# Winograd block sums in more pairs of a long product, and in two further products

### What does this kernel compute?

```python
# first block: hidden width 4096 ("f1" is h2 @ w_ff1, "f2" is the long product with w_ff2)
h2 = rms_norm(x, norm2_g[l])
x = x + jnp.square(jax.nn.relu(h2 @ w_ff1[l])) @ w_ff2[l]
...
# second part, two layers, hidden width 2816 ("fg", "fu" and the down product "fd")
h = jax.nn.silu(x @ w_gate) * (x @ w_up)
x = layer_norm(ALPHA * x + h @ w_down, ln_ffn_g, ln_ffn_b)
```

### What was edited?

- The long product has sums in eight of its 13 pairs (2, 3, 5, 6, 8, 9, 11, 12) instead of six (every second one), so that some pairs with sums follow each other directly.
- Each of the two down products (11 units per column half) now has six pairs of both column halves, and three of them (2, 3, 5) use the seven products of sums. VectorE makes the token sums in the gate and up chunks 2, 3 and 5, and in pairs 2 to 5 the weight sums and all low halves; ten folds into `X` take in the scale `ALPHA` and come ahead of the layer norm.
- The buffer of split weight sums is freed in two halves: TensorE signals after the products of the first two sums and after those of the last two.
- In the `f1` stage the refinement of the root mean square (`half_variance`, `refine_columns` and two small products) is done ahead of chunk 7 instead of chunk 2.
- Scratch buffers lie elsewhere (`wsum` in `f1q`; `hsum`, `hShi`, `hSlo` beside the feed-forward buffers).

```diff
-MIXED = 13
-SUMS = (2, 4, 6, 8, 10, 12)
+MIXED = {"f2": 13, "fd0": 6, "fd1": 6}
+SUMS = {"f2": (2, 3, 5, 6, 8, 9, 11, 12), "fd0": (2, 3, 5), "fd1": (2, 3, 5)}
...
-            g.append((f"fd{i}_{c}", f"w_down{i}", KF2, c * W, W, "T"))
+            g.append((f"fd{i}_{c}", f"w_down{i}", KF2, c * W, W, "M"))
...
-                if u in own_lows:
+                if any(u in own for own in own_lows.values()):
                     continue
...
-            def sum_highs(s):
-
-                if s == 0:
-                    act.wait_ge(S["w_used"], landed(f"f1_{DFF // HW - 1}"))
-                else:
-                    act.wait_ge(S["u_used"], s)
-                for half in range(2):
-                    act.wait_ge(S["u_sum"], 2 * s + half + 1)
-                    fn(wshi[:, 2 * half:2 * half + 2, :], wsum[:, 2 * half:2 * half + 2, :], ACT.Copy)\
+            def sum_highs(stage, s):
+
+                g, wsum = SUM_FIRST[stage] + s, sums_of[stage][0]
+                if s == 0:
+                    act.wait_ge(S["w_used"], landed(tokens_free[stage]))
+                for part in range(2):
+                    if s:
+                        act.wait_ge(S["u_used"], 2 * g - 1 + part)
+                    act.wait_ge(S["u_sum"], 2 * g + part + 1)
+                    fn(wshi[:, 2 * part:2 * part + 2, :], wsum[:, 2 * part:2 * part + 2, :], ACT.Copy)\
                         .then_inc(S["u_hi"], 1)
...
-                if c == 2:
+                if c == 7:
                     v.wait_ge(S["rstd"], 2)
                     link(half_variance(0, NT, ss[:, 0:NT], D, 1e-6))
...
+                    made = token_sums(f"fd{i}", c, hm) if c in SUMS[f"fd{i}"] else None
                     V.tensor_tensor(Hlo[:, 2 * c:2 * c + 2, :], hm, Hhi[:, 2 * c:2 * c + 2, :].bitcast(F32),
                                     ALU.subtract).then_inc(S["h_lo"], 1)
+                    if made:
+                        split_sums(*made)
+                mixed_lows(f"fd{i}")
                 if i == 1:
                     v.wait_ge(S["x7_b"], 2)
+
+                def scaled_fold(t, c, bank):
+
+                    x = X[:, t, c * W:(c + 1) * W]
+                    return V.scalar_tensor_tensor(out=x, in0=x, scalar=1.0 if bank else ALPHA, in1=pm[:, bank, :],
+                                                  op0=ALU.mult, op1=ALU.subtract if c else ALU.add)
+                link(fold(scaled_fold))
...
                 three(pm[:, 3, :], *sum_side(1), wshi[:, 0, :], wslo[:, 0, :], opens, ends)
-                three(pm[:, 2, :], *sum_side(0), wshi[:, 1, :], wslo[:, 1, :], opens, ends)
-                pe.wait_ge(S["u_lo"], 2 * s + 2)
+                three(pm[:, 2, :], *sum_side(0), wshi[:, 1, :], wslo[:, 1, :], opens, ends).then_inc(S["u_used"], 1)
+                pe.wait_ge(S["u_lo"], 2 * g + 2)
...
-                product(f"fd{i}_0", Hhi, Hlo, ready=lambda j: (S["h_lo"], n * i + j + 1))
-                product(f"fd{i}_1", Hhi, Hlo, 0, KF2 // UK - APART - 1)
+                mixed_pairs(f"fd{i}", Hhi, Hlo, lambda p: (S["h_lo"], n * i + p + 1))
+                product(f"fd{i}_1", Hhi, Hlo, MIXED[f"fd{i}"], KF2 // UK - APART - 1)
```

More of the change, by code:

```diff
@@ L61 @@
 STEP = {"T": UK, "F": UK, "B": 2 * UK}
-MIXED = 13
-SUMS = (2, 4, 6, 8, 10, 12)
+MIXED = {"f2": 13, "fd0": 6, "fd1": 6}
+SUMS = {"f2": (2, 3, 5, 6, 8, 9, 11, 12), "fd0": (2, 3, 5), "fd1": (2, 3, 5)}
+SUM_FIRST = {"f2": 0, "fd0": len(SUMS["f2"]), "fd1": len(SUMS["f2"]) + len(SUMS["fd0"])}
 PARTIAL = ("aq0a", "aka", "mo0a", "mo1a", "ao0a", "ao1a", "ao0b", "ao1b")
@@ L150, in gemm_plan @@
         if mode == "M":
+            mixed = MIXED[name[:-2]]
             if c0 == 0:
-                units += [(w, UK * p, UK, col, W) for p in range(MIXED) for col in (0, W)]
-            units += [(w, UK * p, UK, c0, W) for p in range(MIXED, kt // UK)]
+                units += [(w, UK * p, UK, col, W) for p in range(mixed) for col in (0, W)]
+            units += [(w, UK * p, UK, c0, W) for p in range(mixed, kt // UK)]
             left[n % 2] += 1
@@ L375, in build @@
         f1q = sb("f1q", [P, NT, D], where=m2)
[L376 to L379, removed]
+        fShi = sb("fShi", [P, len(SUMS["f2"]), 4, P], F32R, m2)
+        fSlo = sb("fSlo", [P, len(SUMS["f2"]), 4, P], F32R, m2)
         m2.close()
@@ L420, in build @@
         pwt = sb("pwt", [P, 2, NT, W], where=m4)
+        hsum = sb("hsum", [P, 4, BANK], where=m4)
+        hShi = sb("hShi", [P, len(SUMS["fd0"]), 4, P], F32R, m4)
+        hSlo = sb("hSlo", [P, len(SUMS["fd0"]), 4, P], F32R, m4)
         m4.close()
@@ L474, in build @@
             s_acc s_eac s_xe s_st s_stc s_yo s_yod b_row b_e0 b_e b_m b_y b_yd y_ss y_n c_out c_hi c_lo
-            u_sum u_hi u_lo u_used f1_s ln_in ln_sum ln_rs xh h_x h_g h_hi h_lo a_kd g_x g_s x_end t_half x7_t x7_f x7_c x7_b q_in act_seq dve_seq out_done""".split()
+            u_sum u_hi u_lo u_used x_sum ln_in ln_sum ln_rs xh h_x h_g h_hi h_lo a_kd g_x g_s x_end t_half x7_t x7_f x7_c x7_b q_in act_seq dve_seq out_done""".split()
         S = {n: sem(n) for n in names}
@@ L497, in build, with pair_units @@
         wshi, wslo = (XT[:, i].rearrange("p k t -> p (k t)").rearrange("p (j n) -> p j n", n=BANK) for i in range(2))
-        def pair_units(p):
-            at = chunks["f2_0"][2] - (DFF // P // UK - MIXED) - 2 * MIXED + 2 * p
+        f1sum = f1q[:].rearrange("p t d -> p (t d)").rearrange("p (j n) -> p j n", n=BANK)
+        sums_of = {"f2": (f1sum, fShi, fSlo), "fd0": (hsum, hShi, hSlo), "fd1": (hsum, hShi, hSlo)}
+        tokens_free = {"f2": f"f1_{DFF // HW - 1}", "fd0": f"fu0_{DFF2 // HW - 1}", "fd1": f"fu1_{DFF2 // HW - 1}"}
+        def pair_units(stage, p):
+            _, first, end, _, _, _, _ = chunks[f"{stage}_0"]
+            at = end - (end - first - MIXED[stage]) - 2 * MIXED[stage] + 2 * p
             return at, at + 1
-        own_lows = range(pair_units(SUMS[0])[0], pair_units(MIXED)[0])
-        sum_high_at = {pair_units(p)[1] + 1: s for s, p in enumerate(SUMS)}
-        sum_pairs = {pair_units(p)[1]: s for s, p in enumerate(SUMS)}
+        own_lows = {stage: range(pair_units(stage, SUMS[stage][0])[0], pair_units(stage, MIXED[stage])[0])
+                    for stage in MIXED}
+        sum_rights = {pair_units(stage, p)[1]: (stage, s) for stage in MIXED for s, p in enumerate(SUMS[stage])}
         def landed(name):
@@ L627, in _ @@
                     nc.gpsimd.tensor_tensor(X[:, t, :], X[:, t, :], lnr[:, 1, :], ALU.add).then_inc(S["x7_b"], 1)
-                if u in own_lows:
+                if any(u in own for own in own_lows.values()):
                     continue
-                if u == own_lows[-1] + 1:
+                if u - 1 in [own[-1] for own in own_lows.values()]:
                     pool.wait_ge(S["w_lo"], u)
@@ L663, in high_halves @@
                         act.wait_ge(S["w_used"], u - SPLIT + 1)
-                    if u in sum_pairs:
+                    if u in sum_rights:
                         fn(piece(whi, u)[:, 1, :], piece(raw, u)[:, 1, :], ACT.Copy).then_inc(S["w_hi"], 1)
@@ L668, in high_halves @@
                     split[0] += 1
-                    if u in sum_high_at:
-                        sum_highs(sum_high_at[u])
-            def sum_highs(s):
+                    if u - 1 in sum_rights:
+                        sum_highs(*sum_rights[u - 1])
+            def sum_highs(stage, s):
+                g, wsum = SUM_FIRST[stage] + s, sums_of[stage][0]
                 if s == 0:
-                    act.wait_ge(S["w_used"], landed(f"f1_{DFF // HW - 1}"))
-                else:
-                    act.wait_ge(S["u_used"], s)
-                for half in range(2):
-                    act.wait_ge(S["u_sum"], 2 * s + half + 1)
-                    fn(wshi[:, 2 * half:2 * half + 2, :], wsum[:, 2 * half:2 * half + 2, :], ACT.Copy)\
+                    act.wait_ge(S["w_used"], landed(tokens_free[stage]))
[4 more added lines that the diff above has]
+                    fn(wshi[:, 2 * part:2 * part + 2, :], wsum[:, 2 * part:2 * part + 2, :], ACT.Copy)\
                         .then_inc(S["u_hi"], 1)
@@ L1662, in _, with token_sums @@
             turn("x2", XThi, XTlo, lambda f: acol("norm2_g", f), first=2)
+            def token_sums(stage, c, bank):
+                s = SUMS[stage].index(c)
+                _, hi, lo = sums_of[stage]
+                t4 = bank.rearrange("p f t -> p (f t)").rearrange("p (j t) -> p j t", t=P)
+                s4 = pm[:, s % 2, :].rearrange("p (j t) -> p j t", t=P)
+                spare = f1r if stage == "f2" else sg
+                a11, a21, s2 = spare[:, 0, 0:P], spare[:, 0, P:2 * P], spare[:, 1, 0:P]
+                link(V.tensor_copy(spare[:, 0, :], bank[:, 0, :]))
+                link(V.tensor_tensor(s4[:, 0:2, :], t4[:, 0:4:3, :], a21.unsqueeze(1).to_broadcast([P, 2, P]),
+                                     ALU.subtract))
+                for o in (s2, s4[:, 2, :]):
```

(106 more changed lines are left out.)

### Where does the old version spend its time?

How to read it: one execution, slowest core, us unless ns; L and a number is a source line. 1 busy time by engine, 2 the same in 40 slices (tenths; PEclk the granted TensorE clock), 3 DMA queues, 4 the chain that set the end, 5 groups by cost and what they waited for, 6 DMA issues and landing times.

```text
span 1218.7 us, 18391 instructions
## 1 busy us (share of the span) xinstructions
PE 1209.5 (99%) x7391; PEld 1048.8 (86%) x7391; DVE 583.0 (48%) x1019; ACT 666.7 (55%) x899; POOL 896.8 (74%) x389
## 2 busy tenths in 40 slices
PE   9999999999999999999999999999999999999998
PEld 8987888888888888899999888888889878888887
DVE  6847546330356688546662254331053673334025
ACT  6873757655457665446544464444356666444433
POOL 7977468659868810868589788889867548998974
PEclk9999999999999999999999999999999999999999
DMA  9755355537746666646466766666648445676652
GB/s 302 210 162 173 105 154 161 150 103 220 210 123 180 199 209 201 199 129 183 130 175 217 255 192 190 191 189 198 199 127 281 136 120 170 191 203 185 208 166 70
DMA packets 147771, 218.32 MB, mean 179 GB/s; under 512 B 9392, under 2 KB 79591, under 8 KB 147687
## 3 DMA queue, kind: packets, MB, share of 16 engines
q1 hardware_dynamic: 144295, 209.92, 57.1%
q10 hardware_dynamic: 3392, 7.23, 1.7%
HBM read 216.08 MB, written 1.05 MB: 178 GB/s over the span
## 4 chain that ended last, share of the span: by engine, by line
PE 97%; DVE 1%; ACT 1%; DMA 0%; issue 0%; SPq 0%; DVEq 0%; ACTq 0%
PE acc L2237 17%; PE acc L2274 10%; PE acc L2275 10%; PE acc L2276 10%; PE acc L2244 9%; PE pm L2290 5%; PE acc L2281 4%; PE acc L2283 4%; PE acc L2284 4%; PE acc L2203 2%; PE acc L2204 2%; PE acc L2205 2%; PE acc L2709 1%; PE acc L2708 1%; PE acc L2452 1%; PE acc L2710 1%
## 5 line engine op out<-in xcount | busy, mean ns | idle before, releaser
L633 POOL TENSOR_TENSOR wlo<-raw,whi 128x1024 fp32r<-128x1024 f32 (+4 forms) x382 | 891.6, 2367 | 309.4 <-ACT whi L647 253.8
L647 ACT ACTIVATE whi<-raw 128x1024 fp32r<-128x1024 f32 (+4 forms) x404 | 405.9, 1029 | 249.4 <-PE acc L2276 96.7
L2237 PE MATMUL acc<-XT,whi 128*128 128x512 f32 x960 | 230.1, 391 | 2.9 <-DVE f1r L1675 2.7
L2237 PEld LDWEIGHTS acc<-XT,whi 128*128 128x128 f32 x960 | 176.2, 188 | 38.1 <-DVE f1r L1675 3.1
L2244 PEld LDWEIGHTS acc<-XT,wlo 128*128 128x128 f32 x960 | 123.3, 191 | 4.8
L2244 PE MATMUL acc<-XT,wlo 128*128 128x256 f32 x960 | 124.8, 283 | 0.0
L2274 PE MATMUL acc<-whi,XT 128*128 128x512 f32 (+4 forms) x296 | 112.6, 380 | 0.1
L2281 PE MATMUL acc<-XT,whi 128*128 128x256 f32 x392 | 111.9, 285 | 0.0
L2283 PE MATMUL acc<-XT,whi 128*128 128x256 f32 x392 | 110.9, 283 | 0.0
L2284 PE MATMUL acc<-XT,wlo 128*128 128x256 f32 x392 | 110.9, 283 | 0.0
L2275 PE MATMUL acc<-wlo,XT 128*128 128x512 f32 (+4 forms) x296 | 110.0, 372 | 0.0
(11 more groups left out here) (493 smaller groups left out, 2140.1 us busy)
## 6 DMA issues: line engine op xcount, KB each, us to landing
raw<-in_w_in SPq DMA_DIRECT2D x68, 512.0 KB, 3.9
raw<-in_w_ff SPq DMA_DIRECT2D x64, 512.0 KB, 3.8
raw<-in_w_gate SPq DMA_DIRECT2D x44, 512.0 KB, 3.9
raw<-in_w_up SPq DMA_DIRECT2D x44, 512.0 KB, 3.8
raw<-in_w_down SPq DMA_DIRECT2D x44, 512.0 KB, 3.9
raw<-in_w_in_mix SPq DMA_DIRECT2D x36, 512.0 KB, 3.7
raw<-in_w_branch SPq DMA_DIRECT2D x16, 512.0 KB, 3.8
raw<-in_w_out_mix SPq DMA_DIRECT2D x16, 512.0 KB, 3.4
```

Of the source, the lines that this page charges most:

```text
L633: nc.gpsimd.tensor_tensor(piece(wlo, u), piece(raw, u), piece(whi, u).bitcast(F32), ALU.subtract).then_inc(S["w_lo"], 1)
L647: return nc.scalar.activation(out_, in_, func, **k)
L2237: T.matmul(acc[:, n % 2, f, :], piece(whi, u)[:, i, f * P:(f + 1) * P], XT[:, :, k, :], start=k == 0, stop=False)
```

### How long did it take before?

| what | value |
|---|---|
| time, median of 3 runs | 1220.47 us (1220.22 to 1220.79) |
| the profiled execution's own time | 1220.47 us |
| its span in the trace | 1218.7 us |
| TensorE matmul busy | 1209.5 us (99%), 7391 matmuls |
| VectorE busy | 583.0 us (48%) |
| ScalarE busy | 666.7 us (55%) |
| GpSimd busy | 896.8 us (74%) |
| granted TensorE clock | full in all 40 slices |
| first matmul of the long product | 428.0 us |
| first matmul of its first unit after the pairs | 495.2 us |
| first matmul of the first down product | 832.5 us |

### Faster or slower?

Run time stayed within half a per cent, up by 0.25%.

The changed kernel takes 1223.71 us (median of 11 runs, 1223.52 to 1225.76) against 1220.47 us before: a ratio of 1.0025, 95% interval 1.0016 to 1.0034. It is slower by 3.2 us, though TensorE does 24 matmuls fewer (7367 for 7391) and is busy 1207.2 us for 1209.5. The span of the profiled execution grew from 1218.7 to 1221.7 us.

A forecast was written before the change was run, and what follows sets the result against it. TensorE was taken to bound the kernel everywhere, at the full clock. Down products -4.0, long product -0.8 and `f1` +1.3 sum to -3.5 us from 1220.47: 1217.0 us, range 1214.8 to 1219.2.

The forecast's parts named there:

- 4.0 us gained in the down products: Two down products: six block products saved at 0.67 us each, no wait for VectorE expected, so all 4.0 us kept.
- 0.8 us gained in the long product: Long product: two block products save 1.3 us; VectorE becomes the limit, so no more than about 0.8 us is kept.
- 1.3 us lost in `f1`: `f1`: TensorE's waits on `f1r` grow from 2.7 us to about 4, adding 1.3 us.
- TensorE's chunk in `f1`: `f1`: TensorE takes 5.9 us per chunk, against VectorE's 7.04 with token sums and 3.93 without.
- some 4.5: `f1`: the accumulators allow some 4.5 us of delay.
- The root's new place: `f1`, chunk 7: root costs VectorE perhaps 6 us at once; with chunks 8 and 9 behind it, waits reach about 4.
- The clock: Whole kernel: TensorE was taken to run at the full clock everywhere; no loss from the clock was given.
- 64.5 us after the start of the product: Long product: VectorE needs 60.4 us from 432.1, to 492.5; TensorE alone 64.5 us from 428.0, also to 492.5.
- three pairs with sums, with two plain pairs as a lead: Down products: two plain pairs (10.8 us) as lead, only three with sums; no wait, folds end well before layer norm.
- The way in which, by the prediction, the time could end slower: Long-product handshakes cost 0.5 us in eight pairs, `f1` loses 3, down products' low halves late: about 1223 us; slower 0.06.

### Why was the prediction wrong?

The prediction was 1217.0 us, from 4.0 us gained in the down products, 0.8 us gained in the long product and 1.3 us lost in `f1`. Measured were 1223.7 us, from 2.2 us gained in the down products, 2.2 us lost in the long product and 3.2 us lost in `f1`.

The main cause of the slower time is the step from six to eight pairs with sums in the long product. It saves TensorE 6 matmuls, 1.4 us, and makes VectorE the limit of two stages, in `f1` together with ScalarE, for which it waits. With six pairs, and all the rest of the change kept, the kernel took 1215.2 us; with eight it took 1223.7: 8.5 us, of which the trace puts 5.8 in `f1` (78.6 to 84.4 us) and 2.7 in the long product (66.7 to 69.4). With the root put back at chunk 2 the same step cost 8.2 us (1217.7 to 1225.9). Among the eight pairs are neighbours, among the six none; no run took the number and the neighbourhood apart.

- **TensorE's chunk in `f1` was mis-sized; this is the first failed step.** The prediction set VectorE's step for a chunk of `f1` (7.04 us with token sums, 3.93 without) against TensorE's, which it took from busy times: "TensorE's chunk takes 16 x (0.240 + 0.130) = 5.9 us". The two groups of 16 matmuls in a chunk overlap, though. In `f1` they are busy 3.82 and 2.08 us, 5.90 in sum, but the next chunk starts 3.65 + 1.91 = 5.57 us after this one. So a chunk with token sums puts VectorE 7.04 - 5.57 = 1.47 us behind, not 1.1, and a plain one gives back 1.64, not 2.0; two of the former and one of the latter lose 1.3 us where the prediction had 0.2. This adds up over chunks 2 to 12, in which all eight chunks with sums lie. From the moving out of chunk 2 to that of chunk 13 (353.87 to 425.34 us) VectorE takes 8 x 7.04 + 3 x 3.93 + 3.3 for the root = 71.4 us. TensorE needs 11 x 5.57 = 61.2 us there, and the two accumulators gave 4.0 us in hand (the prediction had some 4.5): 6.3 us are missing, and `f1` took 6.4 us more than the 77.9 us of its 14 chunks from chunk 2 on. With six pairs VectorE's sum for the same chunks is 6 x 7.04 + 5 x 3.93 + 2.9 = 64.8 us, which fits under 61.2 + 4.0 = 65.2; that kernel shows one wait of 0.4 us.
- **VectorE's steps are not all work.** Each chunk's step holds 1.91 us in which VectorE waits for ScalarE's high half; it was busy 54.5 of the 84.3 us of `f1`. What is too long there is the chain of the two engines, not VectorE's operations alone. No run tried to put other work of VectorE into these waits.
- **The root's new place was taken for part of the cost; it is a gain.** The refinement of the root mean square now comes ahead of chunk 7 instead of chunk 2. The prediction had TensorE's waits in `f1` grow from 2.7 to about 4 us because the root meets a backlog at chunk 7. The waits did become 4.3 us, but that the number was met is luck: `f1` lost 3.2 us, with 1.7 us more in a slow block behind the long wait, and against the root at chunk 2 the new place gained 2.5 us with six pairs and 2.2 us with eight. A likely reason is in the traces, though no run shows it alone: with eight pairs the root took VectorE 5.5 us at chunk 2 and 3.3 at chunk 7, as its small operations met GpSimd's subtractions for longer at chunk 2 (last section).
- **The clock was left out.** In `f1` TensorE's one long wait, 3.55 us behind the root, was followed by a stretch at 1.2 GHz in which 16 matmuls took 5.36 us instead of 3.65, 1.7 us longer. This is no term of the net loss, as far as the runs show. After that wait VectorE waits in `f1` only for ScalarE and never for TensorE, and TensorE waits for VectorE once more near the end, 0.75 us. With less work for VectorE in the long product the same 16 matmuls took 1.2 us longer still, and `f1` ended only 0.2 us later; with the root at chunk 2 the clock stayed full and `f1` was 2.2 us longer. VectorE's chain sets the end of the stage, so what TensorE loses to the clock it would mostly have waited anyway.
- **The long product: the mechanism was named, the size was off.** "VectorE has become the limit, so I keep no more than about 0.8 of the 1.3 us." VectorE was the limit: with 0.6 us less work for it in each pair with sums, this stage went from 69.4 to 66.6 us and the kernel from 1223.7 to 1221.1. But the prediction let VectorE end 64.5 us after the start of the product (492.5 - 428.0), and it ended 67.9 us after it (431.06 to 498.94). Its start was 4.65 us behind TensorE's instead of 4.1, since the backlog from `f1` was carried over. Its step for three pairs was 15.8 us instead of 15.7. And its last two subtractions took 4.56 us instead of 2.35, as GpSimd resumed at that moment; they took 4.56 us with six pairs too, and 6.17 in the kernel before, but there TensorE did not wait for them. Of these 3.4 us more, 0.55 are the start, 2.2 the collision, and the rest longer steps. TensorE's own time was short as well: 143 matmuls in 32.0 us count those cut by the edges of the stretch, and with 0.2267 us from start to start instead of 0.224 its 288 matmuls take 65.3 us, not 64.5.
- **The down products: "all 4.0 us are kept" was too much.** 2.2 us were. In the pairs TensorE does 9 matmuls fewer in each product, which is 2.0 us, and in the first of them the stretch up to the last four units is 1.8 us shorter, 46.3 to 44.5. But in both products TensorE then waits for a low half, which costs 0.67 us each. While VectorE makes the low halves of four pairs, GpSimd stands still for 24.8 us. It resumes without a lead and needs 27.87 / 11 = 2.53 us for a unit, little less than TensorE's 12 x 0.2267 = 2.72, so the lead is not rebuilt when the last units are read one token tile at a time, in half that time. This is read from the traces; no run gave GpSimd its lead back. The timelines of GpSimd and then TensorE in the first down product:

```profile
862.62 27.87 POOL L640 TENSOR_TENSOR wlo<-raw,whi 128x1024 fp32r<-128x1024 f32 x11 [24.78 <-DVE wlo L1698]
```

```profile
888.20 0.50 PE L2239 MATMUL acc<-whi,Hhi 128*128 128x512 f32 x1 [0.43 <-POOL wlo L640]
```

What held: three pairs with sums, with two plain pairs as a lead, do not make TensorE wait for VectorE there, and the folds end before the layer norm needs them. The way in which, by the prediction, the time could end slower had the right total (1223 us) and mostly the right places: `f1` did lose 3 us, and low halves did come late in both down products. In the long product the loss came from VectorE's work and not from handshakes.

### What carries over to other kernels?

Before trading matmuls for work on a second engine, add up that engine's steps, its waits for a third engine included, over the stretch in which the new work lies, and compare the sum with TensorE's time there. Here 64.8 us against 65.2 hid and 71.4 did not, and a saving of 1.4 us on TensorE made the kernel 8.5 us slower. The busy times of two groups of matmuls that follow each other overlap, so their sum is longer than the step: read two neighbouring starts in that stage's timeline. When work is handed from one engine to another for a while, look also at the hand-back: the engine that stood still returns without its lead, and in the same microseconds it may slow the one that is just finishing.

### What did the runs show of the hardware?

GpSimd's subtractions held up VectorE operations that are tiny by themselves. At chunk 7 the first operation of the root, on 128x2 elements, took 2.04 us, from 384.56 to 386.60. GpSimd's subtraction ended at 386.58 (timeline of GpSimd in the changed kernel):

```profile
381.83 4.75 POOL L640 TENSOR_TENSOR wlo<-raw,whi 128x1024 fp32r<-128x1024 f32 x2 [1.47 <-ACT whi L654]
```

With eight pairs and the root at chunk 2, two such operations took 1.45 and 2.33 us, where the same lines took 0.16 and 0.17 us at chunk 7 with GpSimd idle (timelines of VectorE and of GpSimd):

```profile
354.64 1.45 DVE L1738 TENSOR_TENSOR rs<-rs 128x2 f32<-128x2 f32 x1
356.12 2.33 DVE L1739 TENSOR_SCALAR rs<-rs 128x2 f32<-128x2 f32 x1
```

```profile
348.94 9.48 POOL L640 TENSOR_TENSOR wlo<-raw,whi 128x1024 fp32r<-128x1024 f32 x4 [0.34 <-ACT whi L654]
```

Taken singly, GpSimd's third subtraction there ends at 356.07 (353.67 + 2.40) and the fourth at 358.42: VectorE's two operations end at 356.09 and 358.45. Not every small operation was held: just before these, with GpSimd at work, four operations on 128x1 took 0.45 and 0.34 us for two, as at chunk 7 with GpSimd idle (0.45 and 0.33). The third case is the last pair with sums in the changed kernel. There the two subtractions of VectorE began at 494.38 and took 4.56 us instead of 2.35, and GpSimd's two took 6.66 us instead of 4.75:

```profile
494.54 6.66 POOL L640 TENSOR_TENSOR wlo<-raw,whi 128x1024 fp32r<-128x1024 f32 x2 [59.16 <-DVE wlo L1698]
```

Each engine lost about 2 us, as if they took turns. TensorE waited 1.30 us for that subtraction.

The Trainium skill says on the page "SBUF — State Buffer", section "Who interferes with whom", that VectorE and GpSimd share a pair of ports, that a VectorE instruction with two SBUF inputs contends with a GpSimd instruction that reads SBUF, and that in the two-port modes the later one waits for the whole instruction. The end times above, equal within 0.04 us, agree with that.

TensorE's granted clock fell to 1.2 GHz after one wait of 3.55 us, and with eight pairs and the root at chunk 2 it stayed at 2.4 GHz through six waits of up to 1.5 us. Between the changed kernel and the one with shorter work in the long product the same wait of 3.55 us was followed by slow stretches of different length: 5.36 and 6.56 us for the same 16 matmuls; why they differ is not shown.
